# A hybrid encoder step: loads issued a stage earlier, one VectorE order staggered, small products moved between engines

### What is the reference?

```python
z = x @ w_in + b_in                          # split into the inputs of three branches and 3 merge gates
ya = rg_lru(conv(a_x)) * gelu(a_g)           # branch A
yb = stick_breaking(sb_q, sb_k, sb_v)        # branch B; the requests also read a cache of 1024 keys each
hc, state = mlstm(mq, mk, mv, ig, lf)        # branch C, the matrix memory, in blocks
yc = layer_norm_per_head(hc) * ml_norm_g * sigmoid(ml_o)
g = sigmoid(mg)
mixed = g[0] * (ya @ w_pa) + g[1] * (yb @ w_pb) + g[2] * (yc @ w_pc)
x = layer_norm(ALPHA * x + mixed @ w_out)
f = moe(x)                                   # top 4 of 32 experts, clamped SwiGLU
ple = sigmoid(x @ ple_gate_w + ple_gate_b) * (p @ ple_w)
x = layer_norm(ALPHA * x + f + ple)
```

### Which lines change?

Seven places change. In the sampled stage the scores of the new keys go behind the first turned cache tile, and VectorE's work on them goes into the loop. In the matrix memory four mask products become one 512 wide, VectorE adds and divides one tile late, and the last product with the gate moves from VectorE to GpSimd. The merge's first loads are issued by the stage before it, and so are the output projection's first three weight pieces, whose ring goes from 4 buffers to 3. The last tile of the first norm is scaled and shifted by VectorE instead of GpSimd. In the router the chain of small operations is cut in three, behind units 3, 4 and 5; unit 7's residual goes ahead of the second half's weight splits; GpSimd's scatter also waits for those splits; and the writes to the padding rows go from the end to behind unit 0, from another tile.

```diff
-            nc.tensor.transpose(g.bank[4][:, 0:P], g.strict_s[:], g.ident[:]).then_inc(mask_turned, 1)
-            pe.wait_ge(qz_ready, 1)
...
-            last.then_inc(new_prod, 1)
-            pe.wait_ge(mask_step, 1)
+            nc.tensor.transpose(g.bank[6][:, 0:P], g.strict_s[:], g.ident[:]).then_inc(mask_turned, 1)
+
+            def new_scores():
...
+                last.then_inc(new_prod, 1)
+
             for s in range(U + 6):
...
-                if s == 1:
+                if s == 0:
+                    new_scores()
+                if s == 3:
...
-            act.wait_ge(new_prod, 1)
...
+                if s == 0:
+                    flat = g.bank[7][:, 0:G * LS]
+                    act.wait_ge(new_prod, 1)
...
+                if s == 3:
+                    act.wait_ge(new_turned, 1)
+                    nc.scalar.copy(wnT[:].rearrange("p g r -> p (g r)"), g.bank[6][:]).then_inc(new_moved, 1)
...
+                if s == 1:
+                    new_left()
+                if s == 2:
+                    new_weights()
                 if s >= 8 and s % 4 == 0:
                     move_yT(s // 4 - 2)
...
             sp.dma_start(m.o_gate[:], g.mo_d.rearrange("i p n -> p i n")).then_inc(o_in, 16)
+            load_ahead(sp)
             sp.wait_ge(c_ready, 8)
...
+            pool.wait_ge(o_in, 16)
+            for i in range(NT):
+                pool.wait_ge(hat_ready, i + 1)
+                pool.tensor_tensor(hc[:, i, :], hc[:, i, :], m.o_gate[:, i, :], ALU.mult).then_inc(yc_ready, 1)
...
+                nc.tensor.matmul(g.bank[0][:], g.ident[:], mask[:].unsqueeze(1).broadcast_to([P, H, P]), start=True,
+                                 stop=False, skip_group_check=True)
                 for h in range(H):
-                    out = g.bank[0][:, h * P:(h + 1) * P]
-                    nc.tensor.matmul(out, g.sel[:, h, :], m.w[:, cols], start=True, stop=False)
-                    last = nc.tensor.matmul(out, g.ident[:], mask[:], start=False, stop=True)
+                    last = nc.tensor.matmul(g.bank[0][:, h * P:(h + 1) * P], g.sel[:, h, :], m.w[:, cols],
+                                            start=False, stop=(h == H - 1), skip_group_check=True)
                 last.then_inc(w_bank, 1)
...
-            for i in range(NT):
+            def weigh(i):
...
-                if i < NT - 1:
-
-                    dve.wait_ge(c_prod, i + 1)
-                    if i:
-                        dve.wait_ge(c_ready, i)
-                    new_state(c_state, i, 6)
+
+            def add_inter(i):
                 dve.wait_ge(inter_ready, i + 1)
...
+
+            def divide(i):
...
+            for i in range(NT):
+                weigh(i)
+                if i:
+                    add_inter(i - 1)
+                if i < NT - 1:
+
+                    dve.wait_ge(c_prod, i + 1)
+                    if i:
+                        dve.wait_ge(c_ready, i)
+                    new_state(c_state, i, 6)
+                if i:
+                    divide(i - 1)
+            add_inter(NT - 1)
+            divide(NT - 1)
             for b in range(NB):
...
                     last = nc.vector.tensor_scalar(part, part, mv[:, i, h, 0:1], rstd[:, i, h, :], ALU.subtract,
                                                    ALU.mult)
-                link(last)
-                if i == 0:
-                    dve.wait_ge(o_in, 16)
-                nc.vector.tensor_tensor(hc[:, i, :], hc[:, i, :], m.o_gate[:, i, :], ALU.mult).then_inc(yc_ready, 1)
-
-
-def stage_mix(nc, g, mixT, yb, yc):
+                last.then_inc(hat_ready, 1)
...
+    def load_ahead(self, sp):
+        self.load_gate_w(sp, 0, 1, 0)
+        self.load_x(sp, 0)
+        self.load_proj_w(sp, 0, 1, 0)
+        self.load_gate_w(sp, 1, 1, 1)
+        self.load_proj_w(sp, 1, 1, 1)
...
+    WR = 3
...
+    def load(self, sp, n):
+        half, k = divmod(n, DT)
+        sp.dma_start(self.w[:, n % self.WR, :], self.source[:, k, half * 512:(half + 1) * 512]
+                     ).then_inc(self.w_in[n % self.WR], 16)
...
+            def gate_w_high_part(n):
                 act.wait_ge(wg_in[n % 2], 16 * (n // 2 + 1))
                 nc.scalar.copy(wg_hi[:, n % 2], wg[:, n % 2]).then_inc(wg_high, 1)
+
+            def proj_w_high_part(n):
+                kn = SRC[units[n][1]][1]
                 act.wait_ge(wp_in[n % 2], 16 * (n // 2 + 1))
                 nc.scalar.copy(wp_hi[:, n % 2, 0:kn, :], wp[:, n % 2, 0:kn, :]).then_inc(wp_high, 1)
 
-            w_high_part(0)
+            gate_w_high_part(0)
             x_high_part(0)
+            proj_w_high_part(0)
...
-            for n, (half, k) in enumerate(pieces):
-                if n >= WR:
-
-                    sp.wait_ge(w_split, n - WR + 1)
-                sp.dma_start(w[:, n % WR, :], wv[:, k, half * 512:(half + 1) * 512]).then_inc(w_in[n % WR], 16)
+            for n in range(WR, len(pieces)):
+
+                sp.wait_ge(w_split, n - WR + 1)
+                early.load(sp, n)
...
-                pe.wait_ge(x1_ready, i + 1)
+                if i < NT - 1:
+                    pe.wait_ge(x1_ready, i + 1)
+                else:
+                    pe.wait_ge(x1_last, 1)
...
+            dve.wait_ge(norm_in, 32)
+            dve.wait_ge(hat_ready, NT)
+            nc.vector.tensor_tensor(x[:, s, :], x[:, s, :], norm[:, 0, :], ALU.mult).then_inc(last_scaled, 1)
+            dve.wait_ge(last_scaled, 1)
+            nc.vector.tensor_tensor(x[:, s, :], x[:, s, :], norm[:, 1, :], ALU.add).then_inc(x1_last, 1)
...
-            for i in range(NT):
+            for i in range(NT - 1):
...
             pool.wait_ge(gates_kept, 1)
+            pool.wait_ge(w_split, 2 * PIECES)
...
-            for half in range(2):
-                cols = slice(half * 512, (half + 1) * 512)
-                act.dma_start(g.residual_d[T:T + P, cols], x1[:, n % R, :]).then_inc(pad_out, 16)
-                act.dma_start(g.residual_d[T + P:T + SLOTS, cols], x1[0:SLOTS - P, n % R, :]).then_inc(pad_out, 16)
+                if n == 0:
+                    for half in range(2):
+                        cols = slice(half * 512, (half + 1) * 512)
+                        act.dma_start(g.residual_d[T:T + P, cols], pT_hi[:, half, 0:512].bitcast(F32)
+                                      ).then_inc(pad_out, 16)
+                        act.dma_start(g.residual_d[T + P:T + SLOTS, cols],
+                                      pT_hi[0:SLOTS - P, half, 0:512].bitcast(F32)).then_inc(pad_out, 16)
             act.wait_ge(pad_out, 64)
...
+
+            def count_blocks():
...
+            def place():
...
+            def set_control():
...
                 add_bias(n)
                 if n + 2 < len(units):
                     rows_low(n + 2)
+                add_residual(n)
                 if n == NT - 2:
                     for m in range(PIECES, 2 * PIECES):
                         weight_low(m)
-                add_residual(n)
                 if n == 3:
+                    count_blocks()
+                if n == 4:
                     place()
+                if n == 5:
+                    set_control()
...
+                sem = early.enter_context(stage_semaphores(nc))
+                mix_early = MixInputs(nc, late, sem, g)
...
-                    stage_mlstm(nc, g, m, ycT)
+                    stage_mlstm(nc, g, m, ycT, mix_early.load_ahead)
...
+                with ExitStack() as pieces:
+                    out_early = OutInputs(nc, pieces, sem, g)
+                    stage_mix(nc, g, xT, qT, ycT, mix_early, out_early)
...
+                    stage_out(nc, g, xT, xT, out_early, route.load_ahead)
                 stage_route(nc, g, xT, route)
```

More of the change, by code:

```diff
@@ L1512, in turn_y @@
                 last.then_inc(y_turned, 1)
-            nc.tensor.transpose(g.bank[4][:, 0:P], g.strict_s[:], g.ident[:]).then_inc(mask_turned, 1)
-            pe.wait_ge(qz_ready, 1)
[L1516 to L1522, removed]
-            last.then_inc(new_prod, 1)
-            pe.wait_ge(mask_step, 1)
+            nc.tensor.transpose(g.bank[6][:, 0:P], g.strict_s[:], g.ident[:]).then_inc(mask_turned, 1)
+            def new_scores():
+                pe.wait_ge(qz_ready, 1)
+                for p in range(G):
+                    for par in range(2):
+                        b = 2 * p + par
+                        for h in range(H):
+                            last = nc.tensor.matmul(g.bank[7][32 * h:32 * h + 32, p * LS:(p + 1) * LS], qz[:, h, b, :],
+                                                    k_new[:, h, b * LS:(b + 1) * LS], start=(par == 0),
+                                                    stop=(par == 1), skip_group_check=True)
+                last.then_inc(new_prod, 1)
             for s in range(U + 6):
@@ L1626, in _ @@
             dve.wait_ge(mask_turned, 1)
-            nc.vector.tensor_reduce(less[:], g.bank[4][:, 0:P].rearrange("p (b t) -> p t b", t=LS), AX_X, ALU.add
```

(102 more changed lines are left out.)

54 lines of the change are left out of this document (18 added, 36 removed).

### What does the profiler show before the change?

How to read it: one execution, slowest core, us unless ns; L and a number is a source line. 1 busy time by engine, 2 the same in 40 slices (tenths; PEclk the granted TensorE clock), 3 DMA queues, 4 the chain that set the end, 5 groups by cost and what they waited for, 6 DMA issues and landing times. The chain is left out here.

```text
span 2785.3 us, 40710 instructions
## 1 busy us (share of the span) xinstructions
PE 2556.0 (92%) x15168; PEld 2300.0 (83%) x15168; DVE 1580.5 (57%) x2533; ACT 1331.9 (48%) x2070; POOL 632.1 (23%) x494
## 2 busy tenths in 40 slices
PE   7999999998887899999989788799999999999990
PEld 7998887886566899999978467699999999999980
DVE  4656411227557445444444464677677777677774
ACT  4665411135322434334331321577777777777762
POOL 1000200024011011111114141333433433433433
PEclk9999999999998899999999889899999999999995
DMA  8221322230772665555542212788888888888864
GB/s 248 75 64 51 97 99 80 83 121 1 279 220 18 171 169 133 133 146 148 142 153 91 94 56 78 262 254 263 275 253 266 275 250 264 275 252 266 276 178 162
DMA packets 391376, 467.99 MB, mean 168 GB/s; under 512 B 21566, under 2 KB 314550, under 8 KB 391259
## 3 DMA queue, kind: packets, MB, share of 16 engines
q1 hardware_dynamic: 369160, 395.81, 46.4%
q0 software_dynamic: 17760, 60.34, 9.0%
q10 hardware_dynamic: 4338, 10.23, 1.0%
HBM read 397.62 MB, written 68.70 MB: 167 GB/s over the span
## 5 line engine op out<-in xcount | busy, mean ns | idle before, releaser
L3134 PE MATMUL banks<-slot_rowsT,expert_w_high 128*128 128x384 f32 x2048 | 604.0, 363 | 0.2 <-issue 0.2
L3136 PE MATMUL banks<-slot_rowsT,expert_w_low 128*128 128x192 f32 x2048 | 515.3, 252 | 0.0
L3136 PEld LDWEIGHTS banks<-slot_rowsT,expert_w_low 128*128 128x128 f32 x2048 | 392.8, 192 | 1.2
L3134 PEld LDWEIGHTS banks<-slot_rowsT,expert_w_high 128*128 128x128 f32 x2048 | 386.0, 188 | 2.0 <-issue 0.6
L3170 ACT CAST expert_w_high<-expert_w 128x2048 fp32r<-128x2048 f32 x128 | 238.2, 1909 | 20.6 <-DMA expert_w<-in_exp_w 20.6
L3229 DVE TENSOR_TENSOR expert_w_low<-expert_w,expert_w_high 128x2048 fp32r<-128x2048 f32 x96 | 216.8, 2284 | 21.4 <-ACT expert_w_high L3170 21.4
L3039 POOL TENSOR_TENSOR expert_w_low<-expert_w,expert_w_high 128x2048 fp32r<-128x2048 f32 x32 | 147.5, 4609 | 265.2 <-ACT expert_w_high L3170 265.2
L2082 PE MATMUL banks<-xT_chunk_high,w_gates_high 128*128 128x384 f32 x576 | 193.1, 335 | 14.6 <-DVE xT_chunk_low L2150 14.6
L2083 PE MATMUL banks<-xT_chunk_low,w_gates_high 128*128 128x384 f32 x576 | 193.0, 335 | 0.0
L2084 PE MATMUL banks<-xT_chunk_high,w_gates_low 128*128 128x384 f32 x576 | 192.9, 335 | 0.0
L3295 DVE TENSOR_TENSOR expert_w_low<-expert_w,expert_w_high 128x1024 fp32r<-128x1024 f32 x128 | 157.0, 1227 | 54.6 <-ACT expert_w_high L3199 54.6
(11 more groups left out here) (499 smaller groups left out, 6129.2 us busy)
## 6 DMA issues: line engine op xcount, KB each, us to landing
expert_w<-in_exp_w SPq DMA_DIRECT2D x128, 1024.0 KB, 8.9
expert_w<-in_exp_w SPq DMA_DIRECT2D x32, 2048.0 KB
w_gates<-in_w_in SPq DMA_DIRECT2D x72, 512.0 KB, 4.6
cached_k<-in_cache_sb_k SPq DMA_DIRECT2D x16, 1024.0 KB, 9.9
cached_v<-in_cache_sb_v SPq DMA_DIRECT2D x16, 1024.0 KB, 10.4
w_stream<-in_w_in SPq DMA_DIRECT2D x48, 256.0 KB, 4.0
w_proj<-in_w_pa SPq DMA_DIRECT2D x24, 512.0 KB, 5.1
w_stream<-in_w_in SPq DMA_DIRECT2D x16, 512.0 KB, 4.9
```

The lines of the kernel that those rows point to most:

```text
L3134: nc.tensor.matmul(out[:, 0:2 * SLOTS], hi, xgT[:, par, k].rearrange("p a s -> p (a s)"), start=(k == 0), stop=(k == DT - 1), skip_group_c ...
L3136: last = nc.tensor.matmul(out[:, 0:SLOTS], lo, xgT[:, par, k, 0, :], start=False, stop=(k == DT - 1), skip_group_check=True)
```

### How long did it take before?

| | |
|---|---|
| median of 3 runs | 2781.17 us (2777.9 to 2792.32) |
| the profiled execution's own time | 2787.05 us |
| its span | 2785.3 us |
| TensorE, matmuls busy | 2556.0 us (92%) |
| VectorE busy | 1580.5 us (57%) |
| ScalarE busy | 1331.9 us (48%) |
| GpSimd busy | 632.1 us (23%) |
| mean granted TensorE clock | 0.958 of full speed |

### What did the forecast say?

The prediction took TensorE, busy for 92% of the span, to bound the kernel and summed savings over its waits: 35 us off 2781 gives 2746 us, with 2732 to 2764 as the range.

### Did it help?

Faster: a run takes 1.2% less time than it did.

The kernel takes 2749.22 us (median of 4 runs, 2747.91 to 2751.43) where the kernel before took 2781.93 us (median of 4). The ratio is 0.9876, with a 95% interval from 0.986 to 0.9892: 1.24% faster, 32.7 us by the medians. The profiled execution has a span of 2749.7 us, 35.6 us under the span of before.

What follows compares the result with a forecast made beforehand.

Steps and rivals of the forecast that it cites:

- the sampled stage: Sampled stage: its change was forecast to give 2 us.
- the router: Router: chain cut in three hides partly in slack of 7 us units, and the clock falls less; 10 us off.
- the `w_out` pieces: Output projection: early pieces save about 4 us, the ring of three gives about 2 back; 2 us off.
- The wide mask: Matrix memory: one wide mask product streams the same columns as before, so it gains nothing.
- The stagger: Matrix memory, before the closing turns: VectorE adding and dividing one tile late saves perhaps 3 us.
- The gate product: Matrix memory, closing turns: taking the 0.69 us product from VectorE, nine times, saves 4 us at most.
- The merge's head: Merge's first product: of 14.6 us waited for late loads, one rounding, one split and the stage change remain; 9 us off.
- The last tile of the norm: First norm: two GpSimd passes of 2.39 us should take about 1.2 us each on VectorE; 3 us off.
- The padding writes: Behind the last residual: four issues of about 0.5 us, which then land, leave the end; 3 us off.
- The scatter: Router, GpSimd: starts some 35 us later, lasts 52 us, and still ends before the stage.

### Why the prediction held, and where its steps did not

The main cause of the 32.7 us is that TensorE, which bounds the kernel, was fed sooner or in a better order in four places: 11.4 us in the scan of the matrix memory, 10.1 us at the head of the merge, 8.6 us in the router's units and 5.5 us in the sampled stage. These four make the 35.6 us of the spans; what the other places gave and took cancels. The time of 2749.22 us lies 3 us from the forecast 2746, inside 2732 to 2764. That it lies so near is in part luck: the scan and the sampled stage gave 12 us more than forecast, and the closing turns, the `w_out` pieces, the router and the small steps gave about as much less.

**The wide mask: that it streams "the same columns: nothing" was the step that failed.** The columns are the same, but in the old order the instructions took turns between a product over 4 partitions and one over 128, eight times a tile. With that order put back and all else changed, the scan took 75.0 us in place of 63.6, and the kernel 2759.66 us in place of 2749.22. With four narrow masks grouped ahead of the four selector products, the kernel took 2750.25 us and the scan 63.7. So the turns cost, not the width: eight steps took 3.23 us where the grouped ones take about 2.05. At a turn the next weights' load began only together with its product, and not 0.11 us ahead of it as among products of one kind. The Trainium skill, on the page "TensorEngine Tiling (Array Packing)", section Key Properties, says that a change of the tiling mode drains TensorE. These runs agree in that a turn costs, about 1.2 us over the eight products of a tile; whether products over 4 and over 128 partitions run in different modes, they do not show.

**The stagger (VectorE adds and divides one tile late), forecast at 3 us, was right in neither case.** Without the new order of TensorE it was worth nothing (75.0 us with it, 74.9 before). With the new order it was worth 6.2 us: taken back together with the gate product, which lies in a later stretch, it made the scan 69.8 us, and TensorE waited 5.7 us for VectorE's weights. Of the 11.4 us, the order of the products alone would thus have given about 5, and the stagger the rest on top of it. A shorter stream on one engine made the other one's order matter.

**The gate product moved to GpSimd, forecast to save up to 4 us, cost 1.6 us.** The forecast took VectorE's 0.69 us off each tile and left its four scalings as they were. On GpSimd the product takes 1.30 us, and VectorE stands meanwhile. The instructions that write `hc` in the changed kernel, 864 to 886 us (duration ns min/median/max):

```profile
L2015 DVE TENSOR_SCALAR hc<-hc,hc_mean_var,hc_rstd x36: 332/334/1324, 865.6 to 882.2; 128x128 f32<-128x128 f32 x36
...
L1819 POOL TENSOR_TENSOR hc<-hc,ml_o x9: 1262/1298/1299, 866.9 to 882.6; 128x512 f32<-128x512 f32 x9
```

Three of a tile's four scalings take 334 ns and one up to 1324: about the time of the product beside it. A tile takes 1.98 us in place of 1.75. The Trainium skill, "GPSIMD Engine Reference", section Specifications, says that GpSimd shares its SBUF interfaces with VectorE, and that VectorE's instructions in a two-port mode or with two SBUF inputs contend for them; this trace agrees in that VectorE was held, up to 1324 ns for 334; which of the two cases this is, it does not show. It did little harm, and a faster product would have given little, since the stage also waits for the stores of the requests' states. Before the change these ended at about 904.9 us, behind the last turned copy at 903.5, so the turns did not set the stage's end. With the product back on VectorE the turns took 14.7 us, yet the merge's first product came 9.1 us behind them in place of 4.9.

**The merge's head: 9 us forecast, 10.1 measured, for half the reason.** The forecast put it all on the loads that the stage before issues. With the loads alone made late again, TensorE waited 9.5 us instead of 4.4; only with ScalarE's and VectorE's old order at the head as well (projection weights before x) did it wait 14.6 us as before. So the old order cost 5.1 us and the late loads another 5.1. The diff showed the order, and the row of ScalarE's 4.13 us wait was there to be read.

**The `w_out` pieces: a saving of 2 us forecast, a cost of 2.8 us measured.** The first three pieces came early, and their ring went from 4 buffers to 3. The head's wait went only from 7.18 to 5.60 us, because it also held the rounding of the mixed rows (1.2 us of VectorE among it), which early pieces don't bring forward. The ring of three then fed the products more slowly: the sync engine took 16.22 us for 13 pieces where it had taken 16.35 us for 16, and the products took 3.5 us longer. Of that, 1.5 us are waits behind the head's (3.1 before, 4.6 after); another 1.4 us, by estimate, are the clock, whose mean over the first 15 us was 0.79 where it had been 0.88. That the ring is the cause is read from these rows, not shown alone: a ring of four with the early pieces wasn't tried.

**The router: 10 forecast, 8.6 measured.** The waits fell only from 16.3 to 12.0 us, but from the chain on the granted clock stayed at full speed where it had been 0.70 and 0.79 in two stretches of 15 us. From unit 3 on, where the chain of small VectorE operations begins, the products took 9.0 us less. With the chain in one piece alone they took 4.4 us longer again, with the residual behind the weight splits alone 3.2 us; 1.4 us comes only with both.

**Smaller steps.** The last tile of the norm, moved to VectorE, gave 2.3 us (3 forecast; 1.23 and 1.22 us on VectorE for 2.34 each on GpSimd). The padding writes, moved ahead, gave about 1.9 us (3 forecast): the last residual row still takes 3.8 us from the end of its issue to the next stage, where it took 5.8 with the padding behind it. Neither was tried alone. The sampled stage gave 5.5 us where 2 were forecast: its first ten microseconds had TensorE busy for 5.87 us at a clock of 0.87 before, and for 8.76 us at full clock after, as the cached keys are turned while the new keys' work waits its turn. This stretch wasn't tried by itself, so its cause is argued. The scatter, held back until the weight splits, began at 1636.8 us and issued its last at 1687.2 us, ahead of the router's last product at 1695.7, as forecast.

### What carries over to other kernels?

Read TensorE's stream by the time from one instruction to the next, not by its idle time: a stretch that counts as fully busy held 11 us here that went with a new order of the same products, once VectorE could keep up, and 5 us without that. Group products that contract over the same number of partitions. Where two engines run a loop side by side, price a change of one with the other's change in place, since the stagger was worth 0 or 6 us by that alone. And when a stage's first operation waits, write down every operation that an engine does ahead of it: half of what that wait lost was order, not loads.

### What did the runs show of the hardware?

Eight TensorE products that took turns between 4 and 128 partitions took 3.23 us; the same eight in two groups took 2.07 us, and with one wide product 2.04 us, all at full clock and with no idle time in the records; at a turn the weights' load began only with its product. A VectorE scaling that takes 334 ns took up to 1324 ns beside a GpSimd product of 1.30 us. And at the end of the matrix memory the last stores of the requests' states landed 11.7 to 13.1 us after the last was issued, long enough to set the stage's end.
